# A hybrid decoder layer on eight cores: new places and PSUM banks for all engines' steps in a tile

## The chip, the cores and the metric

The kernel runs on the 8 cores of one Trainium2 chip, each core with its own share of the batch and no exchange between them. The metric is the device time in microseconds (us) of the slowest core, the median of the runs. Engines: TensorE (PE; PEld is its weight load), VectorE (DVE), ScalarE (ACT), GpSimd (POOL), and SyncE (SP), which only issues transfers.

## The reference

```python
D_MODEL, BATCH, SEQ = 1024, 16, 2048          # D_FF = 2816, DEPTH = 1
...
mod = c_act @ ada_w[l] + ada_b[l]
sh1, sc1, g1, sh2, sc2, g2 = ...
u = rms_norm(h, norm_mix_pre[l]) * (1.0 + sc1) + sh1
y = hybrid_mixer(u, ...)
h = h + g1 * rms_norm(y, norm_mix_post[l])
u = rms_norm(h, norm_ffn_pre[l]) * (1.0 + sc2) + sh2
y = conv_ffn(u, ffn_w_up[l], ffn_conv_w[l], ffn_w_down[l])
h = h + g2 * rms_norm(y, norm_ffn_post[l])
```

`hybrid_mixer` projects u once and splits the columns: a sliding-window attention (8 query heads, 2 key/value heads, window 128, sinks, relative bias), and a gated DeltaNet (4 heads of 128; a short causal conv on q, k and v, normed q and k, a decay per head, the delta rule in chunks of 64, which needs a triangular solve per chunk and carries a state from chunk to chunk). Each branch is projected to 1024 columns, multiplied by a sigmoid gate (more columns of the same projection), the two are added, and one output projection follows. `conv_ffn` is an MLP with a causal conv of width 3 between the up-projection and gelu(gate) * value. Input and output are float32; weights go through TensorE as bfloat16.

## The kernel before

Each core has 2 sequences of 4 tiles of 512 tokens: tiles 0 to 7, with a tile in 4 blocks b of 128 tokens. What is to be done for a tile is cut into named steps, and a step is a generator on each engine that has a part in it. The names, with the lines of the kernel before: `xA.b`, `xB.b`, `xT.h.k`: square and norm of x, its scaling, and the transposes (ACT L1259, POOL L1937, DVE L1569, PE L945). `q`, `k`, `v`, `cvP`, `cvN`, `z`: the projections (PE L963, L1008) and the conv of DeltaNet's columns; `cd`, `cf`: coefficients of the two convs at the start of a tile on GpSimd (L1906). `ss`: GpSimd's norms of q and k, with their powers (L1958, L1959, L1962). `at.b.n`: attention of block b (PE L1028 to L1054). `dn.b.n.j`: DeltaNet of block b, where n = 0 to 22 runs over gate matmuls (n = 1, PE L1082; its exponential is ACT L1407, the gate product POOL L1977, the decay products POOL L1982 and L1987, and F with its product Fp ACT L1413 and POOL L1993), the solve (PE L1106 to L1120, with ACT L1421 and DVE L1765 copying U out of PSUM) and the state's update (PE L1130 to L1156, ACT L1424, POOL L2016). `ma.n`, `md.n`: a branch's projection with its gate (PE L1171; DVE L1792). `wo.b`: the output projection; `pw`, `pr.pw`, `y.pw`, `po.pw.b`: its norm and the residual's addition (POOL L2034); `pnA.b`, `pnB.b`, `pnT.k`: square, power and scaling, and transposes for the MLP (ACT L1285, POOL L1941, DVE L1597, PE L953). `up.n.0` and `.1`, `ge`, `hi`: the up-projection with conv and gelu; `dw`: the down projection; `var.p2`, `pr.p2`, `y.p2`, `po.p2.b`: its norm and addition (DVE L1822, POOL L2034). `ada` and `adal`: the modulation vectors and the loads of ada_w for them (POOL L1871). `ld`: a weight unit into one of the four buffers of the ring `wring` (`wr0` to `wr3`), by GpSimd's queue with a cast (L1866) at its first use or two, after which it is kept as bfloat16 in DRAM (`wsc_*`) and loaded by SyncE.

No scheduler decides at run time. Tables of numbers, `PLACES_OF` with a place in a steady tile for each step and engine, and `HEAD_OF` with places of their own for tiles 0 and 1, are sorted by engine, and each engine runs its steps in that order, waiting on semaphores for what others make:

```python
_x1, _b1 = _head.get(f"{_t}:{_name}", (_x + _t * PERIOD, _b))
...
ORDER = {eng: [f for _, f in sorted((x, f) for f, x in at.items())] for eng, at in AT.items()}
```

A word is `name@banks=place`, the banks (0 to 7) being those of PSUM into which a step of TensorE writes; `PERIOD` is 274.2. A place is no time that is waited for, only a key to sort by. As places of tile t + 1 overlap those of tile t, attention and DeltaNet of the next tile run between the matmuls of the MLP of this one. The order of weight units in the ring, and so the order of their loads, follows from TensorE's order (`UNITS`, `_add_transfers`). A step that takes a bank waits for the readers of what was in it.

Of the kernel before, what the change touches and what calls it, by code (L numbers as in the profile page):

```python
# [153 lines left out]
ada.2@614=-641.706 xT.0.0@2=-297.891 xT.0.1@1=-297.248 xT.0.2@7=-295.720 xT.0.3@1=-293.876 xT.1.0@5=-261.758 xT.1.1@4=-261.156 xT.1.2@6=-260.727  # L154
xT.1.3@4=-258.182 q.0@5=-235.490 v.0@4=-231.033 q.1@5=-229.598 v.1@7=-228.910 q.2@1=-228.714 q.3@0=-225.449 cvP.0@7=-220.569 cvP.1@6=-219.024 cvP.2@4=-219.002
k@5=-216.792 cvP.3@2=-212.400 cvP.4@5=-210.344 cvP.5@0=-209.608 cvP.6@6=-206.391 cvP.7@3=-205.766 cvP.8@4=-191.103 z.0@3=-190.483 cvN.0@2=-190.335
cvP.9@0=-189.513 z.1@1=-189.404 cvP.10@3=-189.326 cvN.1@6=-188.062 cvP.11@7=-186.413 z.2@6=-185.941 at.0.0@6=-179.284 z.3@7=-178.688 at.0.1@0=-177.877
cvN.2@6=-177.062 at.0.2@0=-169.182 cvN.3@5=-167.917 cvN.4@7=-167.038 at.0.3@6=-166.943 cvN.5@5=-165.410 at.1.0@2=-161.394 at.0.4@1=-160.117 cvN.6@5=-158.851
at.0.5@2=-158.836 cvN.7@1=-158.418 at.1.1@6=-158.096 dn.0.0.0=-155.814 at.1.2@3=-155.375 at.0.6@7=-155.272 at.1.3@1=-155.104 at.2.0@4=-154.103 dn.1.0.0=-153.515
at.1.4@5=-153.027 dn.0.1.0=-152.400 at.2.1@6=-151.991 at.0.7@4=-151.963 dn.1.1.0=-151.190 dn.0.2.0=-150.833 at.1.5@6=-149.214 at.2.2@5=-148.891  # L160
dn.1.2.0=-147.609 at.2.3@4=-135.977 at.3.0@5=-134.337 dn.0.4.0=-129.613 at.1.6@3=-128.117 dn.1.4.0=-126.874 at.3.1@1=-125.623 dn.0.5.0=-118.825
dn.1.5.0=-116.840 dn.0.6.0=-113.756 dn.1.6.0=-109.997 dn.0.7.0=-109.933 dn.1.7.0=-108.712 dn.0.8.0=-108.328 dn.0.9.0=-107.693 ada.3@703=-106.633
dn.1.8.0=-106.132 ada.4@361=-105.455 dn.1.9.0=-104.453 dn.0.10.0=-103.757 dn.1.10.0=-103.405 dn.0.11.0=-95.514 dn.1.11.0=-94.017 dn.0.12.0=-89.463
dn.1.12.0=-88.367 dn.0.13.0=-85.743 dn.1.13.0=-81.441 dn.0.14.0=-81.364 dn.0.15.0=-80.719 at.1.7@1=-79.520 dn.1.14.0=-79.296 dn.0.16.0=-77.809 dn.1.15.0=-76.962
at.2.4@2=-75.019 at.2.5@7=-74.896 at.3.2@3=-74.330 dn.0.17.0=-73.727 at.2.6@2=-67.819 dn.0.18.0=-64.545 dn.1.16.0=-64.528 at.3.3@4=-64.483 dn.0.19.0=-61.430
# [2025 lines left out]
```

## Time and profile before

| | us |
|---|---|
| median of 3 runs | 2576.22 |
| their range | 2573.06 to 2867.74 |
| the profiled execution, its time | 2576.17 |
| its span on core 3, the slowest | 2574.6 |
| spans of the 8 cores | 2556.9 to 2574.6 |

Busy on core 3: TensorE 2240.5 us (87% of the span), VectorE 1637.5 (64%), ScalarE 1436.8 (56%), GpSimd 1270.6 (49%); the mean granted clock of TensorE is 0.933 to 0.939 on the eight cores. The profile is one execution on the slowest core. A row of a timeline begins with start and duration; in brackets stands how long the engine was idle before it and who ended that. The middle run of the three and the profiled execution are within 0.1 us, so a sum against the one holds for the other.

### The profile page before, as it was taken

To read this page: it belongs to the slowest core of one execution; us is meant where nothing else is said; L and a number is where in the kernel's file an instruction comes from. 1 tells how busy PE (TensorE), PEld (TensorE's weight loads), DVE (VectorE), ACT (ScalarE), POOL (GpSimd) and SP (SyncE) were. 2 spreads that over 40 slices of the span, in tenths; PEclk is the share of its full clock that TensorE was granted. 3 is DMA by queue.
4 is the path that set the end of the run, shared out by engine and by line. 5 is a ranking of instruction groups with operands and counts; after the bars stand their busy time and mean duration, and the time that the engine had idled before them with its cause. 6 is when DMAs were issued, how large, how long until landed. Compare 5 with 4: busy or idle time off the path is not lost.

```text
span 2574.6 us, 47980 instructions; the slowest of 8 cores (2556.9 to 2574.6 us)
## 1 busy us (share of the span) xinstructions
PE 2240.5 (87%) x14138; PEld 1204.6 (47%) x14138; DVE 1637.5 (64%) x3198; ACT 1436.8 (56%) x3216; POOL 1270.6 (49%) x1245
## 2 busy tenths in 40 slices
...
GB/s 182 167 54 62 115 140 59 107 132 182 213 96 173 198 183 213 121 163 191 162 107 118 124 144 165 108 120 140 180 88 127 126 157 132 113 107 119 131 150 88
DMA packets 60440, 351.26 MB, mean 136 GB/s; under 512 B 6899, under 2 KB 8092, under 8 KB 33308
## 3 DMA queue, kind: packets, MB, share of 16 engines
q1 hardware_dynamic: 46652, 257.69, 29.1%
...
q8 instruction: 123, 2.02, 0.3%
q14 instruction: 129, 1.06, 0.1%
...
## 4 chain that ended last, share of the span: by engine, by line
PE 66%; DVE 12%; issue 8%; DMA 6%; ACT 4%; POOL 2%; DVEq 1%; POOLq 0%; ACTq 0%; SPq 0%
PE ps L963 32%; PE ps L1221 11%; DMA wr<-wts 3%; PE ps L1198 2%; PE ps L1171 2%; PE ps L1008 2%; DVE ps L1680 2%; PE ps L1185 2%; DVE rA L1676 2%; PE ps L1106 2%; PE ps L945 1%; PE ps L1120 1%; PE ps L953 1%; PE ps L1116 1%; PE ps L1082 1%
## 5 line engine op out<-in xcount | busy, mean ns | idle before, releaser
L963 PE MATMUL ps<-uT,wr 128*128 128x512 bf16 x4928 | 1138.7, 382 | 27.4 <-DVE rA L1641 6.2
L963 PEld LDWEIGHTS ps<-uT,wr 128*128 128x128 bf16 x4928 | 469.5, 98 | 559.1 <-issue 60.7
L1221 PE MATMUL ps<-wr,rH 128*128 128x512 bf16 x1408 | 324.1, 379 | 0.5 <-DVE rF L1840 0.4
L2048 POOL TENSOR_TENSOR rF<-rF 128x511 f32<-128x511 f32 x176 | 223.0, 1269 | 140.3 <-DVE rF L1840 103.9
L2040 POOL TENSOR_TENSOR rH<-rF 128x512 bf16<-128x512 f32 x176 | 223.6, 1272 | 122.0 <-ACT rF L1493 113.6
L1641 DVE SCALAR_TENSOR_TENSOR rA<-ps,vec,rA 128x509 f32<-128x509 f32 (+2 forms) x288 | 211.9, 747 | 69.1 <-ACT hdn L1340 49.0
L1221 PEld LDWEIGHTS ps<-wr,rH 128*128 128x128 bf16 x1408 | 133.8, 98 | 140.0 <-issue 1.8
L1762 DVE TENSOR_TENSOR rN<-ps,mk 128x512 bf16<-128x512 f32 x192 | 130.1, 685 | 76.7 <-PE ps L1106 76.1
L2034 POOL TENSOR_TENSOR xh<-xh,rH 128x1024 f32<-128x1024 f32 x64 | 151.6, 2369 | 38.1 <-DVE rH L1819 31.8
L1479 ACT ACTIVATE rF<-ps,vec 128x510 f32<-128x510 f32 x176 | 121.9, 693 | 73.3 <-POOL rH L2040 43.0
L1831 DVE SCALAR_TENSOR_TENSOR rF<-ps,vec,rF 128x510 f32<-128x510 f32 x176 | 131.0, 744 | 44.0 <-ACT hff L1480 43.2
L1418 ACT ACTIVATE rN<-ps 128x512 bf16<-128x512 f32 x160 | 93.7, 601 | 111.8 <-PE ps L1116 111.8
L2022 POOL TENSOR_TENSOR rH<-rH 128x512 bf16<-128x512 f32 x64 | 73.8, 1154 | 166.4 <-DVE rH L1798 159.1
L1838 DVE SCALAR_TENSOR_TENSOR rF<-ps,vec,rF 128x510 f32<-128x510 f32 x176 | 130.8, 743 | 37.4 <-ACT rF L1488 37.1
L1484 ACT ACTIVATE rF<-ps,vec 128x510 f32<-128x510 f32 x176 | 121.8, 692 | 42.6 <-PE ps L963 41.5
L1835 DVE SCALAR_TENSOR_TENSOR rF<-ps,vec,rF 128x511 f32<-128x511 f32 x176 | 131.9, 750 | 18.4
L1372 ACT ACTIVATE rA<-rA,nm 128x256 bf16<-128x256 f32 (+1 forms) x256 | 126.3, 499 | 25.1 <-DVE nm L1682 21.6
L2012 POOL TENSOR_TENSOR rN<-rN,half 128x4 f32<-128x4 f32 x32 | 32.8, 1025 | 209.0 <-DVE rN L1782 208.9
L1198 PE MATMUL ps<-wr,rH 128*128 128x512 bf16 x512 | 124.9, 401 | 12.1 <-POOL rH L2022 3.3
L1488 ACT ACTIVATE rF<-ps,vec 128x511 f32<-128x511 f32 x176 | 123.6, 702 | 6.9 <-POOL rF L2048 6.9
L1339 ACT ACTIVATE rA<-ps,vec 128x509 f32<-128x509 f32 x96 | 66.0, 688 | 106.2 <-PE ps L963 106.1
L2027 POOL TENSOR_TENSOR por<-por,half 128x1 f32<-128x1 f32 x64 | 39.0, 610 | 148.0 <-DVE por L1809 84.2
...
## 6 DMA issues: line engine op xcount, KB each, us to landing
wr<-wsc_up SPq DMA_DIRECT2D x61, 1024.0 KB, 5.0
wr<-wts POOLq DMA_DIRECT2D x54, 1024.0 KB, 13.0
wr<-wsc_dn SPq DMA_DIRECT2D x22, 1024.0 KB, 5.0
...
```

Of the source, the lines that this page charges most:

```text
L963: i = mm(out=p, lhsT=wu[:, kc, c0:c0 + 128], rhs=uT[t % 2][:, kc, :], start=kc == 0, stop=kc == KC - 1)
L1198: i = mm(out=p[:, 512 * hf:512 * hf + 512], lhsT=m1[:, kc, blk(b)], rhs=wo_[:, kc, :], start=kc == 0, stop=kc == KC - 1)
L1221: i = mm(out=p, lhsT=hidT[:, fc, blk(b)], rhs=wd[:, f, :], start=fc == 0, stop=fc == NPAIR - 1)
L1372: i = fn(out=P[:, h, 0:nk], in_=sc[i_ % 2][:, e, 0:nk], func=AF.Exp, bias=nm[g % 2][:, h:h + 1], accum_out=den[g % 2][:, h:h + 1])
L1641: stt(out=acc[:, c % 2, sh:T], in0=p[:, 0:T - sh], scalar=vc(V_DNC, jt * 12 + c), in1=acc[:, c % 2, sh:T], op0=ALU.mult, op1=ALU.add).then ...
L1762: tt(out=S["Z"], in0=pb(f"y{l}"), in1=mk[:, l, :].unsqueeze(1).to_broadcast([128, 4, 128]), op=ALU.mult).then_inc(*VD.up(f"z{l}"))
L1831: stt(out=acc[:, 0, 2:T], in0=p[:, 0:T - 2], scalar=vc(V_FFC, pr), in1=acc[:, 0, 2:T], op0=ALU.mult, op1=ALU.add).then_inc(*V_up.up("g0"))
L1835: stt(out=acc[:, 0, 1:T], in0=p[:, 0:T - 1], scalar=vc(V_FFC, 44 + pr), in1=acc[:, 0, 1:T], op0=ALU.mult, op1=ALU.add).then_inc(*V_up.up(" ...
L1838: stt(out=acc[:, 1, 2:T], in0=p[:, 0:T - 2], scalar=vc(V_FFC, NPAIR + pr), in1=acc[:, 1, 2:T], op0=ALU.mult, op1=ALU.add).then_inc(*V_up.u ...
L2034: tt(out=xh[:, b, :], in0=xh[:, b, :], in1=yt[n % 2], op=ALU.add).then_inc(*G_po.up("x"))
L2040: tt(out=hidT[:, pr, :], in0=ffp[pr % 3][:, 0, :], in1=ffp[pr % 3][:, 1, :], op=ALU.mult).then_inc(*G_hid.up("h"))
L2048: tt(out=acc, in0=acc, in1=fft[pr % 2][:, 1:T], op=ALU.add).then_inc(*G_up.up("v"))
```

## The change

Only the two tables change, and `HEAD_OF` gets words for tile 7. All code from `def _words` on is the same, 102 lines further down (a line Lx of before is Lx+102 after). Each engine runs the same steps. In the sorted orders, 1212 of TensorE's 1988 steps stand at another index (by 1.1 places on average, 10 at most), 1394 of ScalarE's 1878 (1.9, 39), 1402 of VectorE's 1877 (2.0, 89), 877 of GpSimd's 1084 (3.0, 53) and 166 of SyncE's 307 (at most 9). 664 of 1218 assignments of banks differ. The diff is some 700 lines of numbers; of GpSimd's words for tile 0, the first lines, and the first words for tile 7:

```diff
-0:xA.1=-1130.117 0:cd=-467.307 0:adal.2=-433.875 0:adal.3=-432.100 0:xA.3=-354.724 0:xA.0=-351.588 0:cvS.0=-332.826 0:cvS.1=-325.834 0:cvS.2=-294.738
...
+0:xA.1=-1095.522 0:cd=-490.466 0:adal.3=-479.714 0:xA.3=-371.494 0:cvS.0=-355.989 0:cf=-334.833 0:adal.2=-310.882 0:cvS.1=-288.159 0:cvS.2=-275.692
...
+7:cd=1532.439 7:xA.0=1570.553 7:xA.1=1611.592 7:xA.2=1644.386 7:xA.3=1649.587 7:cvS.0=1704.303 7:cvS.1=1716.528 7:cvS.2=1723.420 7:cvS.3=1731.352
```

GpSimd in tile 0, where it issues the loads of ada_w for two modulation vectors (`adal.2` into rF, `adal.3` into rH) and the load of weight unit z into wr1; before:

```order
L1906 TENSOR_TENSOR cdn<-hdn,vec 128x12
L1871 DMA rF<-ada_w 128x4096 x2
L1871 DMA rH<-ada_w 128x4096 x2
L1866 DMA wr1<-wts 128x4096
L1951 TENSOR_TENSOR rA<-dqk 128x512 x3
L1937 TENSOR_TENSOR pnr<-pnr,half16 128x1
L1919 MEMSET hff 128x88
```

The same place after:

```order
L2008 TENSOR_TENSOR cdn<-hdn,vec 128x12
L1973 DMA rH<-ada_w 128x4096 x2
L1968 DMA wr1<-wts 128x4096
L2053 TENSOR_TENSOR rA<-dqk 128x512
L2021 MEMSET hff 128x88
L2031 TENSOR_TENSOR cff<-hff,vec 128x44
L2032 TENSOR_TENSOR ctmp<-hff,vec 128x44
L2034 TENSOR_TENSOR cff<-cff,ctmp 128x44
L2035 TENSOR_TENSOR cff<-hff,vec 128x44
L1973 DMA rF<-ada_w 128x4096 x2
```

The pair of loads into rF went from before wr1's load to behind it, with a conv step and the MLP conv's coefficients between.

VectorE in a steady tile, at the attention branch's projection `ma` of tile 4, where x of tile 5 is scaled (`xB.5.3`, into xnb1), the gate product of `ma.4.0` writes rH, and U is copied (rN); before:

```order
L1564 TENSOR_SCALAR pnr<-pnss 128x1
L1762 TENSOR_TENSOR rN<-ps,mk 128x512
L1569 TENSOR_SCALAR xnb1<-xnb1,pnr 128x1024
L1809 TENSOR_SCALAR por1<-p2ss 128x1
L1792 SCALAR_TENSOR_TENSOR rH<-rH,ps 128x512
L1765 CAST rN<-ps 128x512
```

The same place after, where L1894 is the gate product, L1671 the scaling and L1911 the variance (`var.p2.3`) that `pr.p2.3` needs:

```order
L1894 SCALAR_TENSOR_TENSOR rH<-rH,ps 128x512
L1864 TENSOR_TENSOR rN<-ps,mk 128x512
L1671 TENSOR_SCALAR xnb1<-xnb1,pnr 128x1024
L1911 TENSOR_SCALAR por1<-p2ss 128x1
L1894 SCALAR_TENSOR_TENSOR rH<-rH,ps 128x512
L1867 CAST rN<-ps 128x512 x2
```

The first gate product went from two behind the scaling to two ahead of it.

GpSimd in a steady tile, between the output projection of tile 4 and the transposes of its normalized rows: the power of `pr.pw.3`, `ss.5`, DeltaNet's gate product (L1977), the residual's addition (L2034) and the power of `pnA.4.3` (L1941), then the decay products (L1982, L1993); before:

```order
L2027 TENSOR_TENSOR por1<-por1,half16 128x1
L1958 TENSOR_TENSOR rinv<-ssc,half16 128x16
L1959 TENSOR_TENSOR pcol<-ssc,half16 128x16
L1962 TENSOR_TENSOR pcol<-pcol,bcol 128x16
L1977 TENSOR_TENSOR rN<-cst,rN 128x512
L2034 TENSOR_TENSOR xh<-xh,rH 128x1024
L1977 TENSOR_TENSOR rN<-cst,rN 128x512
L1941 TENSOR_TENSOR pnr<-pnr,half16 128x1
L1982 TENSOR_TENSOR rN<-dqk,rN 128x512
L1993 TENSOR_TENSOR rN<-rN,pcol 128x512
```

The same place after (L2136 the addition, L2079 the gate products, L2089 and L2095 the decay products, L2043 the power of `pnA.4.3`):

```order
L2129 TENSOR_TENSOR por1<-por1,half16 128x1
L2060 TENSOR_TENSOR rinv<-ssc,half16 128x16
L2061 TENSOR_TENSOR pcol<-ssc,half16 128x16
L2064 TENSOR_TENSOR pcol<-pcol,bcol 128x16
L2136 TENSOR_TENSOR xh<-xh,rH 128x1024
L2079 TENSOR_TENSOR rN<-cst,rN 128x512
L2089 TENSOR_TENSOR rN<-dqk,rN 128x512
L2079 TENSOR_TENSOR rN<-cst,rN 128x512
L2095 TENSOR_TENSOR rN<-rN,pcol 128x512
L2043 TENSOR_TENSOR pnr<-pnr,half16 128x1
```

The addition went ahead of the first gate product, and the power behind both decay products.

## Rows read from the trace of the kernel before

**Rows 1.** The chain that ended last, by engine.

```profile
PE 66%; DVE 12%; issue 8%; DMA 6%; ACT 4%; POOL 2%; DVEq 1%; POOLq 0%; ACTq 0%; SPq 0%
```

**Rows 2.** By stretch: length; PE, PEld, DVE, ACT, POOL busy; clock; DMA share; GB/s.

```profile
1313.00:1600.00 287.00, 270.63 (x1765) 148.07 (x1763) 202.77 (x397) 178.28 (x404) 153.22 (x147) 0.96 0.39 133
...
1567.00:1613.00 46.00, 36.50 (x229) 20.77 (x227) 35.25 (x75) 31.09 (x76) 27.43 (x23) 0.78 0.35 126
...
2340.00:2575.00 235.00, 183.87 (x895) 87.08 (x893) 101.30 (x181) 93.92 (x199) 103.58 (x83) 0.89 0.37 123
```

**Rows 3.** Transfers issued in 85:88 and 95:96 (KB, us to landing); TensorE's timeline.

```profile
rH<-ada_w POOLq DMA_DIRECT2D x2, 1024.0 KB, 28.7
...
wr<-wts POOLq DMA_DIRECT2D x1, 1024.0 KB, 29.1
...
124.57 6.25 PE L1008 MATMUL ps<-wr,uT 128*128 128x512 bf16 x16 [3.74 <-DMA wr<-wts]
```

**Rows 4.** ScalarE's timeline, tile 0.

```profile
215.20 1.06 ACT L1259 ACTIVATE jk<-xnb 128x1024 bf16<-128x1024 f32 x1 [8.07 <-DMA xnb<-x]
216.26 0.58 ACT L1421 ACTIVATE rN<-ps 128x512 bf16<-128x512 f32 x1
```

**Rows 5.** GpSimd's timeline, before the transposes of pn in tile 0.

```profile
418.20 0.22 POOL L1906 TENSOR_TENSOR cdn<-hdn,vec 128x12 f32<-128x12 f32 x1
...
420.86 0.55 POOL L1941 TENSOR_TENSOR pnr<-pnr,half 128x1 f32<-128x1 f32 x1
```

**Rows 6.** Timelines of four engines, tile 4, between wo and the transposes of pn.

```profile
1593.51 2.90 POOL L1958 TENSOR_TENSOR rinv<-ssc,half 128x16 f32<-128x16 f32 x1
...
1600.66 2.34 POOL L2034 TENSOR_TENSOR xh<-xh,rH 128x1024 f32<-128x1024 f32 x1
...
1606.59 2.02 PE L1082 MATMUL ps<-cst,gcol 128*128 128x128 f32 x8
...
1606.82 0.63 ACT L1413 ACTIVATE rN<-rN 128x512 f32<-128x512 f32 x1
1608.76 0.60 ACT L1407 ACTIVATE rN<-ps 128x512 f32<-128x512 f32 x1 [1.30 <-PE ps L1082]
...
1609.30 1.06 ACT L1285 ACTIVATE jk<-xh 128x1024 bf16<-128x1024 f32 x1
...
1610.93 0.56 POOL L1941 TENSOR_TENSOR pnr<-pnr,half 128x1 f32<-128x1 f32 x1 [3.68 <-DVE pnr L1588]
...
1611.65 1.51 DVE L1597 TENSOR_SCALAR rF<-xh,pnr 128x1024 f32<-128x1024 f32 x1
...
1612.57 1.49 POOL L1993 TENSOR_TENSOR rN<-rN,pcol 128x512 f32<-128x512 f32 x1
```

**Rows 7.** Timelines of three engines at the scaling of x, steady tiles.

```profile
586.08 0.75 DVE L1569 TENSOR_SCALAR xnb<-xnb,pnr 128x1024 f32<-128x1024 f32 x1 [0.80 <-POOL pnr L1937]
...
904.17 2.69 DVE L1569 TENSOR_SCALAR xnb<-xnb,pnr 128x1024 f32<-128x1024 f32 x1
...
1472.27 2.15 DVE L1822 SCALAR_TENSOR_TENSOR rH<-rF,por,g2w 128x512 f32<-128x512 f32 x1
...
1475.06 0.75 DVE L1822 SCALAR_TENSOR_TENSOR rH<-rF,por,g2w 128x512 f32<-128x512 f32 x1
...
1477.20 2.35 POOL L2034 TENSOR_TENSOR xh<-xh,rH 128x1024 f32<-128x1024 f32 x1
...
1477.34 2.86 DVE L1569 TENSOR_SCALAR xnb<-xnb,pnr 128x1024 f32<-128x1024 f32 x1 [0.20 <-POOL pnr L1937]
...
1480.24 0.67 DVE L1792 SCALAR_TENSOR_TENSOR rH<-rH,ps 128x512 bf16<-128x512 f32 x1
...
1481.06 0.38 PE L1120 MATMUL ps<-rN 128*128 128x128 bf16 x4 [2.42 <-DVE rH L1792]
...
2054.36 2.76 DVE L1569 TENSOR_SCALAR xnb<-xnb,pnr 128x1024 f32<-128x1024 f32 x1 [0.20 <-POOL pnr L1937]
```

**Rows 8.** TensorE's timeline, tail.

```profile
2372.51 0.59 PE L1156 MATMUL ps<-identb,rN 128*128 128x128 bf16 x4 [4.42 <-POOL rN L2016]
```

More of the change, by code:

```diff
@@ L153 @@
     "PE": """
[L154 to L165, printed above, removed]
@@ L182 @@
-dw.1.2.1=269.980 dw.1.2.2=276.062 dw.1.2.3=279.640 ada.5@345=700.618
+ada.2@422=-717.806 xT.0.0@2=-299.376 xT.0.1@7=-298.954 xT.0.2@7=-294.064 xT.0.3@0=-290.861 xT.1.0@5=-263.396 xT.1.1@4=-261.730 xT.1.2@6=-260.148
+xT.1.3@5=-258.312 q.0@5=-234.795 v.0@4=-233.500 q.1@5=-230.600 v.1@7=-229.753 q.2@5=-228.339 q.3@6=-227.418 cvP.0@7=-225.429 cvP.1@0=-221.620 cvP.2@4=-219.033
+k@2=-217.743 cvP.3@7=-214.902 cvP.4@5=-213.129 cvP.5@0=-212.397 cvP.6@6=-209.448 cvP.7@3=-206.283 cvP.8@5=-197.098 cvP.9@7=-191.375 cvP.10@3=-191.209
@@ new lines @@
+0:cvP.10@3=-197.022 0:z.1@6=-192.325 0:cvP.11@0=-189.257 0:cvN.3@3=-179.676 0:at.0.0@4=-176.786 0:dn.0.0.0=-170.848 0:at.0.1@2=-162.044 0:at.0.2@6=-160.949
+0:cvN.4@3=-152.703 0:z.2@5=-152.442 0:cvN.5@3=-149.634 0:at.0.3@7=-143.808 0:cvN.6@2=-141.872 0:at.0.4@4=-140.079 0:at.1.0@1=-138.032 0:at.0.5@7=-131.539
+0:at.1.1@6=-127.131 0:at.1.2@5=-125.279 0:z.3@3=-124.757 0:cvN.7@4=-112.658 0:at.0.6@6=-112.152 0:dn.1.0.0=-108.351 0:at.1.3@6=-106.007 0:at.0.7@4=-105.350
+0:ada.2@172=-99.542 0:at.2.0@6=-97.329 0:at.1.4@5=-95.215 0:dn.0.1.0=-94.928 0:at.2.1@4=-94.911 0:dn.1.1.0=-94.654 0:at.1.5@7=-94.169 0:dn.0.2.0=-93.912
```

655 lines of the change are left out of this document (381 added, 274 removed).

## The prediction

> **What bounds the kernel now.** I read the chain of waits first, then the busy time by stretches, then the timelines of all five engines with the two orders beside them. The chain [rows 1] gives TensorE 66% of the span and VectorE 12%, the rest to transfers, issue and ScalarE. No engine computes less or more after the change: the same 1988 steps of TensorE, 1878 of ScalarE, 1877 of VectorE, 1084 of GpSimd and 307 of SyncE stand in other places. So only the time in which TensorE stands (or runs at the lower clock) can change. In tile 4's period of 287 us it is busy 270.63 us [rows 2], so 16 us are idle, and six full tiles carry 98 us at most. The worst stretch is 1567 to 1613, where the out-projection of tile 4 ends and its normalization runs beside attention and DeltaNet of tile 5: 36.50 us busy of 46, at a granted clock of 0.78 against the period's 0.96 [rows 2]. The tail, 2340 to 2575, is busy 183.87 us of 235 [rows 2]: mostly DeltaNet's serial chain of tile 7, which has no other tile beside it. What is to be seen is that the idle time is spread in small waits, each ended by one instruction on another engine that stood behind something it did not need. A new order can win only those. I therefore looked, for each wait of TensorE over 2 us, whether the step that ended it now stands earlier, and what stands before it instead.
>
> **Head, weight unit z.** The last transfer of the head for which TensorE waits is a 1 MB weight unit: issued just after 95, landed 29.1 us later, at 124.4 [rows 3]. GpSimd's queue had issued four 1 MB loads of ada_w ahead of it; the pair into rH took 28.7 us to land [rows 3], so they were served one after another, the four pieces and z in about 39 us from 85, or 6.5 to 8 us each. TensorE waited 3.74 us for it at 124.57 [rows 3]. After the change only the pair into rH stands ahead; rF's pair goes behind z, a cast step and the memsets. Two pieces less ahead are 13 us: z lands near 111. TensorE's projection z.0 stands, in the new order, behind cvP.8 to 11 and cvN, so it arrives ready. I take 2.8 of the 3.74 us, since a wait of its followers takes about one of it. The worst end: the later rF pair is wanted by ada.2 and the clock's state differs, 6 us lost; the best: 5 won. **−2.8 (−5 to +6).**
>
> **Tile 0, the square of x for tile 1.** ScalarE's square waited 8.07 us for its transfer at 215.20, and DeltaNet's 0.58 us copy of U stood right behind it at 216.26 [rows 4], with TensorE's next matmul of the chain behind that. After the change the copy stands ahead, as do five other DeltaNet and attention steps; the square now stands ahead of the copy of the state, which then waits in its turn, but for a transfer that is by then landed or nearly so. Of the 8 us the chain gets back the part that no other wait fills. I take a third: **−2.6 (−8 to 0).**
>
> **Tile 0, post stage.** The power for the last block's norm ran at 420.86, behind the conv preparation that began at 418.20 [rows 5], 2.7 us; now it stands ahead. Against it, one step of that preparation's consumers starts later on VectorE. **−2 (−11 to +1).**
>
> **Six times: from the out-projection to the transposes of pn.** Before, GpSimd runs ss.t+1 (1593.51, with its two instructions of 2.90 us [rows 6]), then DeltaNet's first gate product, then the 2.34 us add of the residual at 1600.66; ScalarE's square of the last block starts at 1609.30, behind exponentials that waited for TensorE's gate matmuls of 1606.59 (2.02 us); GpSimd's power follows at 1610.93, VectorE's scaling at 1611.65, and only then the transposes [rows 6]. After: the add stands ahead of the gate product (1.04 us earlier); the square ahead of one attention step, two DeltaNet steps and pnB.2; TensorE's gate matmuls ahead of two attention steps. Against it the power now stands behind q's decay product and Fp on GpSimd, and Fp waits for ScalarE's F (1606.82, 0.63 before). Stepping through the new order with these durations moves the transposes 2.8 us forward. I take 1.5, as TensorE fills part of what is won with work that it did in the gap anyway: 6 × −1.5 = **−9 (−17 to +10.5).** The upper end is rival 3.
>
> **Five times: the gates of the attention branch.** At 1477.34 VectorE's scaling of x for tile 5 took 2.86 us, beside GpSimd's add of 1477.20 (2.35 us); the same instruction took 0.75 us at 586.08, and 2.69 to 2.86 us in all five steady tiles from 904.17 to 2054.36 [rows 7]. Behind it stood the gate product at 1480.24, which frees the PSUM bank for which TensorE's matmul at 1481.06 had waited 2.42 us [rows 7]. That is the clearest wait of the steady tile. After: the gate product stands ahead of the scaling. The adds stay behind pr.p2.3, which now needs a VectorE step queued behind the scaling, so add and scaling no longer meet. The scaling then takes 0.75 us, 2.1 less, and the transposes of x could start at 1479.1 for 1481.5: 5 × −2.4 = **−12 (−21 to 0)**, the far end if the busier TensorE also has a higher clock there, the near one if another bank is late next. The Trainium skill, "SBUF — State Buffer", section "Who interferes with whom", says that such a scaling with both its ends in SBUF can take a port pair shared with GpSimd, and that whoever issues first holds it for the whole instruction; the trace agrees, 0.75 against 2.86 us [rows 7], and without the rule (were the 2.86 us the engine's own) the reordering of the gate product alone would be left of this term.
>
> **Tail.** In tile 7 a gate matmul pair moves between DeltaNet's last inner steps, where it can cover some 1.5 us, a third of a wait such as the one below; but on GpSimd one step of sub-block 2 moves into sub-block 3's chain, and TensorE already waits 4.42 us for GpSimd there, at 2372.51 [rows 8]. The down projection's first steps move in between up's last ones, where TensorE stands without gaps: nothing. **−1 (−3 to +2).**
>
> **Costed at nothing:** the 664 other banks (each take waits for what the new order has freed; a late one shows as TensorE waiting for ScalarE or VectorE inside up), the moves within up, hi and ge of two places or less, hidden by up's own matmuls, which leave no gaps there; if that cover were gone, GpSimd's two steps per pair of up would be late next. SyncE's loads follow TensorE's order, so they move with it.
>
> **Sum:** −2.8 −2.6 −2 −9 −12 −1 = −29.4 us. The profiled execution took 2576.2 us, span 2574.6 and 1.6 around it, the median of the runs the same 2576.2. So 2576.2 − 29.4 = **2546.8 us**, −1.1%. A measurement of this kernel tells about 2% (51.5 us) from no change.
>
> **Rivals.** *1. The waits come back elsewhere.* VectorE and TensorE have a next-latest wait behind each one removed; if the six- and five-fold terms give half or nothing, −8.4 −(0 to 10.5) us: 2558 to 2576. For it: the chain has many releasers, and both terms rest on one late instruction each. Against: the new order moves several steps of the same chain together. *2. Clock.* In 1567 to 1613 the granted clock is 0.78; at full speed the 46 us would hold 10.1 us less [rows 2]. If half of that came back per tile as the stands shrink, 6 × −5 = −30 more: 2517. For it: the low clock stands exactly where TensorE is idle 9.5 us. Against: a stand that only moves leaves it. *3. Slower.* One mechanism: GpSimd's power now behind Fp. If TensorE's gate matmuls still end at 1608.61, then the exponential 0.60 [rows 6], pnB.2 of 1.06 (priced by the like square at 1609.30), F 0.63, Fp 1.49 (1612.57), the power 0.56 and some 0.1 of a hop at each give 1613.4 for VectorE's scaling, against 1611.65 [rows 6]: +1.75 × 6 = +10.5, with all other terms lost 2587. It decides if the gate matmuls come less than 1.75 us earlier; three attention steps fewer stand ahead of them, each shorter than their own 2.02 us, so it is near. *4. A port meets elsewhere.* VectorE's y.p2 (L1822) took 2.15 us at 1472.27 beside such an add [rows 7] and 0.75 at 1475.06, after which the add had not yet begun [rows 7]. In the new order the last y of a tile can meet the two adds that now go back to back: 5 × +1.4 = +7, 2553.8. By the skill's same section, an instruction of VectorE with two inputs in SBUF contends with a GpSimd instruction that reads it. *5. The waits do not end by what I named,* and the order changes nothing: 2576.
>
> **How the numbers follow.** Forecast (2535 to 2560) 0.40; rival 1 0.21; rival 2 0.15; rival 3 0.14; rival 4 0.07; rival 5 0.03. The range 2515 to 2588 takes in the clock case and the slower case. Faster by over 2% means under 2524.7: most of rival 2 and a corner of the forecast, 0.10. Slower by over 2% means over 2627.7, more than rival 3 gives: 0.03. Within 2%: 0.87.
>
> **What would show it.** Right: the scaling at 0.75 us in the five steady tiles and no wait of TensorE for rH there; a period of 282 to 284 us for 287; z.0 without a wait near 113; no U copy behind an 8 us wait in tile 0. Wrong: the scaling still near 2.8; TensorE's wait before the transposes of pn as long or longer with GpSimd's power as releaser; new waits over 2 us in up by bank. What would break the whole sum is a stretch that I took as gapless and that is not, up and its 22 pairs above all.

## The result and the profile after

The changed kernel took 2614.61 us, median of 4 runs, against 2575.24 for the kernel before: a ratio of 1.0144, 95% interval [1.0119, 1.0168]. (Ratios leave out runs in which one die stood at a visibly lower clock, for both kernels.) So it is slower by 1.4%, some 37 us; 2546.8 was predicted, with 2515 to 2588 as range. The profiled execution took 2616.31 us, with a span of 2614.8 us on core 1 (2592.9 to 2614.8 on the eight cores, granted clocks 0.934 to 0.939).

The page after: busy time of each engine, and the chain that ended last.

```profile
PE 2257.3 (86%) x14138; PEld 1200.5 (46%) x14138; DVE 1628.0 (62%) x3198; ACT 1462.1 (56%) x3238; POOL 1263.7 (48%) x1245
...
PE 64%; issue 10%; DVE 10%; ACT 6%; POOL 5%; DMA 4%; DVEq 0%; POOLq 0%; ACTq 0%; SPq 0%
```

The same lines of before are its busy row, here, and [rows 1].

```profile
PE 2240.5 (87%) x14138; PEld 1204.6 (47%) x14138; DVE 1637.5 (64%) x3198; ACT 1436.8 (56%) x3216; POOL 1270.6 (49%) x1245
```

Two things stand out. TensorE runs the same 14138 instructions and is busy 16.8 us longer (2257.3 − 2240.5); the rest of the 40.2 us between the two spans is time in which it stands. And ScalarE has 22 instructions more, 25.3 us of busy time. They are table loads: 88 for 66, where functions of different tables alternate more often (such a load, 1283 ns in each row below, stands ahead of a function of another table than the last).

**Where the time went.** A span alone can't say it. I took, on each of the eight cores of both traces, the start of the first TensorE instruction of each stage, averaged over the cores, and subtracted before from after (us):

| tile | `ma` | `wo` | `pnT` | `dw` |
|---|---|---|---|---|
| 0 | −2.2 | −1.3 | −4.5 | +14.6 |
| 1 | +20.6 | +20.0 | +20.1 | +29.7 |
| 2 | +34.5 | +35.7 | +35.9 | +40.3 |
| 3 | +42.3 | +38.9 | +40.0 | +38.0 |
| 4 | +39.0 | +34.8 | +33.9 | +33.2 |
| 5 | +33.0 | +29.4 | +28.1 | +26.7 |
| 6 | +28.1 | +27.5 | +28.9 | +33.7 |
| 7 | +39.2 | +39.9 | +39.0 | moved |

At the end it is +37.4. (`dw.7` stands earlier because its first steps were moved in between those of `up`; the tail as a whole gives 1.6 us.)

Tile 0 reaches its MLP 4.5 us early. From there to its down projection, the stage `up` of tile 0 beside attention and DeltaNet of tile 1, 19.1 us are lost, half of the whole. Another 5.5 go between dw.0 and pnT.1, 15.8 to pnT.2 and 4.1 to pnT.3. From there to pnT.5 11.9 come back, and from pnT.6 to pnT.7 10.1 are lost. By stages the picture is simpler: the seven stretches from pnT.t to ma.t+1, in which the MLP of tile t runs, lose 25.1, 14.4, 6.4, −1.0, −0.9, 0.0 and 10.3 us, 54.3 in all (33.8 of them in `up`, from pnT to dw, and 20.5 behind it), and everything else together wins 17.

The stretch of the largest loss after (from pnT.0 to dw.0), two longer ones with it, and the tile that corresponds to [rows 2]: length; PE, PEld, DVE, ACT, POOL busy; clock; DMA share; GB/s.

```profile
417.50:543.80 126.30, 106.78 (x678) 57.29 (x676) 88.00 (x178) 87.05 (x192) 71.94 (x72) 0.94 0.42 76
...
418.00:759.00 341.00, 287.37 (x1754) 152.59 (x1753) 203.64 (x390) 180.34 (x394) 164.94 (x164) 0.92 0.66 140
...
759.00:1076.00 317.00, 278.57 (x1758) 147.25 (x1757) 203.67 (x399) 187.02 (x410) 164.35 (x168) 0.95 0.63 154
...
1368.00:1650.00 282.00, 271.12 (x1760) 146.75 (x1757) 200.99 (x397) 180.78 (x404) 150.75 (x143) 0.97 0.39 135
1607.00:1651.00 44.00, 36.09 (x229) 20.01 (x227) 32.62 (x72) 31.92 (x79) 26.75 (x23) 0.84 0.23 88
```

The same stretches before (the tile and its worst piece are in [rows 2]), and behind them `up` of tile 4 before:

```profile
423.90:530.50 106.60, 98.73 (x667) 54.27 (x665) 82.69 (x172) 83.60 (x189) 69.05 (x65) 0.99 0.47 81
...
424.00:742.00 318.00, 278.85 (x1762) 149.50 (x1761) 201.86 (x395) 178.48 (x395) 165.03 (x159) 0.95 0.70 148
742.00:1037.00 295.00, 270.96 (x1740) 145.96 (x1738) 200.91 (x395) 179.93 (x403) 161.86 (x165) 0.96 0.68 169
...
1612.20:1709.30 97.10, 94.60 (x637) 50.75 (x634) 83.59 (x168) 80.58 (x191) 65.51 (x65) 1.00 0.31 112
```

The tile from 1368 takes 282 us for 287: what the prediction spoke of did happen. But `up` of tile 0 takes 126.3 for 106.6 with nearly the same matmuls. TensorE stands 11.6 of those 19.7 us longer (19.5 for 7.9), and is busy 8.1 longer (106.78 for 98.73), at a granted clock of 0.94 for 0.99. The ratio of the mean clocks would account for 5.3 of the 8.1 (98.73 × 0.99/0.94 is 104.0), an estimate, as a mean over the stretch is not the clock under each matmul, and the 11 matmuls more for one or two; so the stands come with a lower clock, which is paid on top of them.

What TensorE waits for there is no single thing. The eight largest of its rows in the view of waits, after (who waited, for whom: us in total, times, longest):

```profile
PE ps L1208 <- ACT rN L1520: 2.6, 4, 1.0
PE ps L1139 <- DVE rF L1942: 2.3, 1, 2.3
PE ps L1065 <- DVE nm L1784: 2.2, 1, 2.2
PE ps L1055 <- DVE rF L1699: 2.1, 1, 2.1
PE ps L1065 <- DVE rF L1942: 1.9, 3, 1.2
PE ps L1218 <- ACT hff L1582: 1.9, 1, 1.9
PE ps L1222 <- DVE rF L1937: 1.5, 1, 1.5
PE ps L1065 <- DVE rF L1937: 1.4, 2, 0.8
```

The same view before has three rows in which TensorE waits for a step that makes nothing it reads:

```profile
PE ps L963 <- ACT hff L1480: 1.8, 1, 1.8
...
PE ps L963 <- DVE rF L1835: 1.5, 1, 1.5
...
PE ps L963 <- DVE rF L1840: 0.3, 1, 0.3
```

L1065 (before: L963) is up's matmul, L1139 attention's transpose, L1208, L1218 and L1222 the solve of DeltaNet, L1942 and L1937 VectorE's part and L1582 ScalarE's part of the conv of up's columns. Five of the eight rows are waits for that conv, three of them by attention or DeltaNet: for a bank of PSUM that the conv has still to read. With the two smaller rows of that kind (1.0 and 0.6 us) and the third of the eight, 12.8 of TensorE's 19.2 us of waits from pnT.0 to dw.0 on core 1 are waits for a bank, against 3.6 of 7.8 before on core 3. None is longer than 2.3 us.

### The profile page after: what moved, and what is told of

It reads as the page before. It is cut to its first block, busy times and chain, and to the rows that moved or that the text cites. A ratio compares the mean times of both kernels' runs of the same rounds, so it can differ in the third digit from the quotient of the medians.

```text
span 2614.8 us, 48043 instructions; the slowest of 8 cores (2592.9 to 2614.8 us)
## 1 busy us (share of the span) xinstructions
PE 2257.3 (86%) x14138; PEld 1200.5 (46%) x14138; DVE 1628.0 (62%) x3198; ACT 1462.1 (56%) x3238; POOL 1263.7 (48%) x1245
## 4 chain that ended last, share of the span: by engine, by line
PE 64%; issue 10%; DVE 10%; ACT 6%; POOL 5%; DMA 4%; DVEq 0%; POOLq 0%; ACTq 0%; SPq 0%
PE ps L1065 32%; PE ps L1323 9%; PE ps L1300 4%; PE ps L1287 2%; DMA wr<-wts 2%; PE ps L1110 2%; PE ps L1273 2%; PE ps L1208 1%; PE ps L1055 1%; PE ps L1218 1%; PE ps L1047 1%; PE ps L1012 1%; PE ps L1222 1%; DMA rN<-selc 1%; DMA xnb<-x 1%
## 5 line engine op out<-in xcount | busy, mean ns | idle before, releaser
L1065 PE MATMUL ps<-uT,wr 128*128 128x512 bf16 x4928 | 1147.1, 383 | 26.3 <-DVE rF L1937 4.2
L1065 PEld LDWEIGHTS ps<-uT,wr 128*128 128x128 bf16 x4928 | 470.5, 99 | 560.7 <-issue 66.3
L2136 POOL TENSOR_TENSOR xh<-xh,rH 128x1024 f32<-128x1024 f32 x64 | 151.0, 2364 | 33.7 <-DVE rH L1921 25.3
L1474 ACT ACTIVATE rA<-rA,nm 128x256 bf16<-128x256 f32 (+1 forms) x256 | 126.4, 498 | 41.6 <-DVE nm L1784 36.3
L1937 DVE SCALAR_TENSOR_TENSOR rF<-ps,vec,rF 128x511 f32<-128x511 f32 x176 | 132.0, 750 | 18.7 <-DVE rF L1935 0.5
L1968 POOL DMA_DIRECT2D wr<-wts x82 | 48.5, 592 | 142.0 <-PE ps L1065 58.8
## 6 DMA issues: line engine op xcount, KB each, us to landing
wr<-wts POOLq DMA_DIRECT2D x54, 1024.0 KB, 10.5
```

What stands on the lines that cost most here:

```text
L1065: i = mm(out=p, lhsT=wu[:, kc, c0:c0 + 128], rhs=uT[t % 2][:, kc, :], start=kc == 0, stop=kc == KC - 1)
L1474: i = fn(out=P[:, h, 0:nk], in_=sc[i_ % 2][:, e, 0:nk], func=AF.Exp, bias=nm[g % 2][:, h:h + 1], accum_out=den[g % 2][:, h:h + 1])
L1937: stt(out=acc[:, 0, 1:T], in0=p[:, 0:T - 1], scalar=vc(V_FFC, 44 + pr), in1=acc[:, 0, 1:T], op0=ALU.mult, op1=ALU.add).then_inc(*V_up.up(" ...
L2136: tt(out=xh[:, b, :], in0=xh[:, b, :], in1=yt[n % 2], op=ALU.add).then_inc(*G_po.up("x"))
```

## Experiments

All kernels of this section hold both sets of tables. Each engine runs the steps of one version up to a count, then those of the other that aren't done yet; a bank goes with TensorE's part. The counts are the steps done at the cuts (None: all that are left), and BEFORE and AFTER name the orders. `_move` and `_back` put one step ahead of or behind another, or behind the step that it followed before. The expectations call their theories by letters; below they are told in words.

**1. Which part of the program costs it.** The head alone:

```diff
-    (lambda: AFTER, {'PE': None, 'ACT': None, 'DVE': None, 'POOL': None, 'SP': None}),
+    (lambda: AFTER, {'PE': 241, 'ACT': 218, 'DVE': 236, 'POOL': 119, 'SP': 11}),
+    (lambda: BEFORE, {'PE': None, 'ACT': None, 'DVE': None, 'POOL': None, 'SP': None}),
```

> The new orders and banks up to TensorE's first transpose of pn in tile 0, the old ones from there. Theory A (the change gains in the head and in steady tiles and loses in the mixed stages of tiles 1 to 3, each where the two traces part): the transposes came 6.4 us earlier, so about 2569 for 2575. Theory B (ScalarE's extra table loads, 22 x 1.28 us, are what costs): 15 loads there before and after, so no change from them and 2575 or a little less. My prediction's own head terms: -7.4, so 2568.

1.0012 [1.0000, 1.0025]. The 4.5 us that the trace of the whole change shows gained at pnT.0 are not to be seen in the time of a kernel that has only the new head. The trace of this one has +1.4 us at pnT.0 and +9.9 at pnT.1: behind the cut, steps in the old order lose 8.5 us. Either the state that the new head leaves costs something, or the cut does; no run tells them apart.

From pnT.0 to pnT.3, that is the MLPs of tiles 0 to 2 with attention and DeltaNet of tiles 1 to 3:

```diff
+    (lambda: BEFORE, {'PE': 243, 'ACT': 223, 'DVE': 238, 'POOL': 122, 'SP': 11}),
+    (lambda: AFTER, {'PE': 984, 'ACT': 925, 'DVE': 936, 'POOL': 551, 'SP': 116}),
+    (lambda: BEFORE, {'PE': None, 'ACT': None, 'DVE': None, 'POOL': None, 'SP': None}),
```

> The old orders up to tile 0's transposes of pn, the new ones until tile 3's, the old ones from there. Theory A: the traces part by 50 us in this stretch, so about 2625 (2612 to 2630). Theory B: 34 table loads for 26 there, 8 x 1.28 = 10 us, so about 2585.

1.0138 [1.0113, 1.0162]: alone nearly the whole loss, though less than the 50 us expected (some 36).

From pnT.3 to pnT.6:

```diff
+    (lambda: BEFORE, {'PE': 984, 'ACT': 923, 'DVE': 938, 'POOL': 550, 'SP': 118}),
+    (lambda: AFTER, {'PE': 1725, 'ACT': 1624, 'DVE': 1635, 'POOL': 923, 'SP': 251}),
+    (lambda: BEFORE, {'PE': None, 'ACT': None, 'DVE': None, 'POOL': None, 'SP': None}),
```

> The old orders up to tile 3's transposes of pn, the new ones until tile 6's, the old ones from there. Theory A: the new steady order is 10.6 us shorter over these three tiles in the traces, so about 2564.5, 0.4% faster. Theory B: 30 table loads for 22, 8 x 1.28 = 10 us longer, 2585.

1.0005 [0.9977, 1.0034]: neither the gain that I had summed nor a loss. Its trace has −7.8 us at pnT.5 and −8.8 at wo.6, but −4.1 at pnT.6 and −3.5 at the end: half of what is won is given back between wo.6 and pnT.6, right ahead of the second cut. Cuts at the transposes often have such a price: from wo to pnT this kernel loses 2.8 us at its first cut too, and the six kernels below whose new order begins at pnT.0 lose 3.5 to 4.1 us from wo.0 to pnT.0, for 0.4 where it begins later.

From pnT.6 to the end:

```diff
+    (lambda: BEFORE, {'PE': 1736, 'ACT': 1634, 'DVE': 1642, 'POOL': 924, 'SP': 253}),
+    (lambda: AFTER, {'PE': None, 'ACT': None, 'DVE': None, 'POOL': None, 'SP': None}),
```

> The old orders up to tile 6's last transpose of pn, the new ones with the places of the last tile from there. Theory A: the mean of the cores lost 10 us from there to the end (5 to dw.6, 5 to ma.7, the rest level), so about 2585 (+0.4%). My prediction's own tail term: -1, so no difference.

1.0055 [1.0039, 1.0072], with −3.8 us at pnT.6, +5.6 at dw.6 and +11.5 at ma.7: once more the loss begins inside an `up`. The four parts add up to 2.1% where the whole costs 1.4%: the cuts have the price told above, and delays may cover each other.

**2. Table loads.** In the changed kernel, the steps of ScalarE that make the tables alternate go elsewhere, in twelve moves:

```diff
+for _t in range(2, 7):
+    _move(("cvS", _t, 0), behind=("g", _t))
+_move(("ge", 1, 15), behind=("at", 2, 3, 3))
+_move(("ge", 1, 21), ahead_of=("es", 2, 3))
+for _t in range(3, 7):
+    _move(("ge", _t - 1, 0), behind=("es", _t, 2))
+_move(("ge", 6, 21), ahead_of=("dn", 7, 2, 1, 0))
```

> The changed kernel with ScalarE's order alone mended where it now goes from one function table to another and back: in tiles 2 to 6 the first silu of the conv behind the decay gate's exponential, one gelu in each of tiles 2 to 6 behind the exponentials of attention, one or two such pairs in tiles 2 and 7. About 16 of the 22 extra table loads go. Theory B: 16 x 1.28 = 20 us come back, 2594 for 2614.6. Theory A: the loads lie mostly beside other waits; less than 8 us come back, 2607 to 2615, or more is lost where a gelu now comes later.

1.0157 [1.0140, 1.0175], with 69 loads instead of 88. The view by lines counts them, after first, then this kernel (line, count, busy us, ns of one, idle before; L1595 and L1946 are gelu, L1474 and L1825 attention's exponential, L1454 and L1805 the silu of DeltaNet's conv):

```profile
L1595 ACT ACT_TABLE_LOAD x25 | 32.1, 1283 | 2.3 <-DVE rF L1937 1.9
L1474 ACT ACT_TABLE_LOAD x22 | 28.2, 1283 | 3.1 <-PE ps L1139 1.8 <-DVE nm L1784 0.9
L1454 ACT ACT_TABLE_LOAD x14 | 18.0, 1283 | 16.1 <-DVE rA L1743 12.9 <-POOL rN L2089 3.1
```

```profile
L1946 ACT ACT_TABLE_LOAD x18 | 23.1, 1283 | 2.2 <-DVE rF L2288 1.9
L1825 ACT ACT_TABLE_LOAD x17 | 21.8, 1283 | 3.0 <-PE ps L1490 1.8 <-DVE nm L2135 0.9
L1805 ACT ACT_TABLE_LOAD x10 | 12.8, 1283 | 4.6 <-POOL rN L2440 3.1 <-DVE rA L2094 1.4
```

The loads were the one item in which an engine does more than before, and the obvious suspect. 19 of them less, 24 us of ScalarE, returned nothing that can be measured. None of the moves touches `up` of tile 0, whose loads come below.

**3. `up` of tile 0 alone.**

```diff
+    (lambda: BEFORE, {'PE': 243, 'ACT': 223, 'DVE': 238, 'POOL': 122, 'SP': 11}),
+    (lambda: AFTER, {'PE': 339, 'ACT': 322, 'DVE': 330, 'POOL': 180, 'SP': 13}),
+    (lambda: BEFORE, {'PE': None, 'ACT': None, 'DVE': None, 'POOL': None, 'SP': None}),
```

> The new orders and banks only for the steps that stand between tile 0's transposes of pn and its first down projection (96 of TensorE's 1988 steps: up of tile 0 beside attention and DeltaNet of tile 1), the old ones before and after. Theory A (place by place): the eight cores' mean lost 19.1 us in this stretch, so 2594 for 2575 (+0.74%), and the loss stays to the end. Theory C (this stretch is late only because the new head hands it another state): no more than 5 us. ScalarE's table loads here are 2 more, 2.6 us, on either.

1.0071 [1.0046, 1.0096], with +14.5 us between pnT.0 and dw.0 (+2.2 to +16.7), most of which last to the end (+14.4). 96 of TensorE's 1988 steps carry half of the loss. One tile later, the new order only from pnT.1 to pnT.2:

```diff
+    (lambda: BEFORE, {'PE': 490, 'ACT': 454, 'DVE': 472, 'POOL': 273, 'SP': 34}),
+    (lambda: AFTER, {'PE': 737, 'ACT': 691, 'DVE': 703, 'POOL': 419, 'SP': 72}),
+    (lambda: BEFORE, {'PE': None, 'ACT': None, 'DVE': None, 'POOL': None, 'SP': None}),
```

> The new orders only from tile 1's transposes of pn to tile 2's, the old ones elsewhere. Theory A: the mean lost 15.8 us there in the changed kernel, so 2591, +0.6%. If the second mixed stage is late only because the first one was: under +0.2%.

1.0073 [1.0057, 1.0089]. These two give 1.44% together, the ratio of the whole; that they match exactly is chance, as each holds a cut, and the other parts (−4.5 to pnT.0, +5.5 from dw.0 to pnT.1, +4.1 to pnT.3, −11.9 to pnT.5, +10.1 from pnT.6 to pnT.7) are left out of it.

**4. What in `up` of tile 0.** Its GpSimd steps in the order of before:

```diff
-    (lambda: AFTER, {'PE': 339, 'ACT': 322, 'DVE': 330, 'POOL': 180, 'SP': 13}),
+    (lambda: AFTER, {'PE': 339, 'ACT': 322, 'DVE': 330}),
```

> As e5, but GpSimd keeps its old order: only TensorE, ScalarE and VectorE have the new one in the stretch. In the new order GpSimd's steps of DeltaNet stand up to 45 places from where they stood and it waits 38 us for VectorE in this stretch for 11 before. Theory D (GpSimd's order, behind which up's conv and product stand, is what jams): most of e5's loss goes, under +0.3%. Theory E (the loss is in TensorE's, ScalarE's and VectorE's orders): as e5 within 4 us.

1.0109 [1.0038, 1.0181]; the stretch costs 19.0 us instead of 14.5. GpSimd's moves are not what costs it; the loss stands without them. Two steps of ScalarE moved, which takes four table loads out (64 instead of 68):

```diff
+_move(("at", 1, 2, 3), ahead_of=("ge", 0, 0))
+_move(("es", 1, 2), behind=("ge", 0, 12))
```

> As e5, with two steps of ScalarE moved: the exponentials of at.1.2.3 ahead of the first gelu (they stand 17 steps later in the new order than in the old) and es.1.2 behind ge.0.12. That takes 4 table loads (5.1 us of ScalarE) out of the stretch. Theory B in this stretch alone (ScalarE's loads and its late exponential hold up's chain): 5 us or more of e5's loss come back. Theory E with the cause elsewhere: less than 3 us.

1.0053 [1.0031, 1.0075]; the stretch costs 10.0 instead of 14.5. The intervals of the two ratios overlap, but the mean span of the eight cores, which varies less than that of the slowest, decides: 2574.2 to 2578.9 us in the six runs of this kernel that its ratio rests on, 2580.7 and 2583.0 in the two of the one without the moves. So the two moves give back 4.5 to 6 of its 18 us. Whether by the loads or by the exponentials that now stand earlier is not separated.

Then the thirteen steps of the four engines that stood furthest from their old place in the stretch, each put back behind its old predecessor:

```diff
+_back("POOL", ('dn', 1, 0, 20, 0))
+_back("ACT", ('at', 1, 2, 3))
+_back("DVE", ('at', 1, 3, 6))
+_back("ACT", ('ge', 0, 9))
+_back("DVE", ('at', 1, 3, 2))
+_back("DVE", ('dn', 1, 1, 11, 0))
+_back("DVE", ('dn', 1, 1, 17, 0))
+_back("ACT", ('at', 1, 2, 2))
+_back("ACT", ('dn', 1, 1, 14, 0))
+_back("ACT", ('es', 1, 3))
+_back("ACT", ('ge', 0, 16))
+_back("PE", ('dn', 1, 1, 13, 0))
+_back("ACT", ('xA', 2, 1))
```

> As e5 (the new order in up of tile 0), with 13 of the stretch's steps put back behind their old neighbours: 7 of ScalarE (two of them take table loads away), 4 of VectorE, 1 of TensorE, 1 of GpSimd. None of them does more than 1 us by a count of who waits for whom. Theory F (the loss is a sum of many steps that each stand a place or two too late, not one misplaced step and no bank alone): two thirds of e5's loss come back, about +0.25% against before. If one step or the banks held it: as e5, +0.7%.

1.0069 [1.0053, 1.0085], the stretch +13.1: two thirds should have come back, so that theory falls. The two banks behind the longest bank waits:

```diff
+BANK["at", 1, 3, 2], BANK["at", 1, 3, 4] = 6, 5
```

> As e5 with two PSUM banks changed: the scores of at.1.3.2 in bank 6 for 1 (up.0.15.0 takes bank 1 three steps behind them and waits 2.1 us for VectorE's reading), the transposes at.1.3.4 in bank 5 for 1 (they wait 2.0 us for VectorE's reading of up.0.18.1). Theory G (bank collisions cost what TensorE is seen to wait): 4 us of the stretch come back, 8 cores' mean at dw.0 near +10.5 for +14.5. Theory H (VectorE and ScalarE are late anyway, and the wait moves to the next step): under 1.5 us.

1.0074 [1.0054, 1.0094], the stretch +15.1. TensorE's timeline of this kernel (core 0; start, duration, and in brackets the wait and its releaser; L1558 is the solve, L1496 attention, L2277 up's conv):

```profile
505.52 0.38 PE L1558 MATMUL ps<-rN 128*128 128x128 bf16 x4 [2.80 <-DVE rF L2277]
...
535.10 0.38 PE L1496 MATMUL ps<-identb,rA 128*128 128x128 bf16 x4 [1.46 <-DVE rF L2277]
```

The same wait for up's conv stands at another step and is 2.80 us long. That theory falls too. Its two halves:

```diff
+# first half
+    (lambda: AFTER, {'PE': 288, 'ACT': 265, 'DVE': 282, 'POOL': 146, 'SP': 13}),
+# second half
+    (lambda: BEFORE, {'PE': 289, 'ACT': 269, 'DVE': 280, 'POOL': 147, 'SP': 13}),
+    (lambda: AFTER, {'PE': 339, 'ACT': 322, 'DVE': 330, 'POOL': 180, 'SP': 13}),
```

> The new orders only from tile 0's transposes of pn to up.0.11.0, the old ones elsewhere. Theory I (the loss arises where TensorE's waits are seen, in the second half): +3 us at dw.0, total +0.1%. Theory J (the first half lets the elementwise engines fall behind and the second half shows it): over +8 us.

1.0028 [1.0015, 1.0042], stretch +3.7. That is more than the 0.1% expected; in its trace 4.1 us more are lost from wo.0 to pnT.0, at the cut.

> The new orders only from up.0.11.0 to tile 0's first down projection. Theory I: +11 us at dw.0, total +0.45%. Theory J: under +6 us.

1.0056 [1.0036, 1.0076], stretch +13.1. The second half carries most of it. From the end of the last matmul of the first half to dw.0, on core 4 of this kernel, then on core 3 before:

```profile
472.80:544.20 71.40, 56.30 (x364) 29.27 (x365) 46.75 (x96) 46.84 (x106) 39.92 (x37) 0.93 0.48 85
```

```profile
473.30:530.50 57.20, 50.07 (x367) 27.64 (x365) 43.15 (x91) 47.31 (x106) 40.36 (x39) 1.00 0.56 95
```

Before, TensorE has the whole clock there and stands 7.1 of 57.2 us. Now it stands 15.1 of 71.4, at a clock of 0.93, and with three matmuls less it is busy 6.2 longer. By the mean clocks 3.8 of the 6.2 would be the clock's (50.07 × 1.00/0.93 is 53.8), an estimate as above.

**5. The best of both.** The middle taken back:

```diff
+    (lambda: AFTER, {'PE': 241, 'ACT': 218, 'DVE': 236, 'POOL': 119, 'SP': 11}),
+    (lambda: BEFORE, {'PE': 984, 'ACT': 923, 'DVE': 938, 'POOL': 550, 'SP': 118}),
+    (lambda: AFTER, {'PE': None, 'ACT': None, 'DVE': None, 'POOL': None, 'SP': None}),
```

> The mirror of e2: the changed kernel with the old orders and banks in its middle, from tile 0's transposes of pn to tile 3's. Theory A (the stretches add up): the eight cores' mean lost 44.5 us there, so it should come down from 2614 to 2570 (2562 to 2578), no slower than the kernel before. If the loss were in how the new head or tail works with the rest, it would stay above 2590.

1.0043 [1.0026, 1.0060]: 1.0 of the 1.4% is back, where all of it was expected. Its trace stands at −0.2 us at pnT.0 and at +13.7 at pnT.3, so behind the new head the old orders lose some 14 us, more than the 8.5 to 10.5 of the first kernel above. The stretches don't simply add up. And only what won, from pnT.3 to the down projection of tile 5:

```diff
+    (lambda: BEFORE, {'PE': 984, 'ACT': 923, 'DVE': 938, 'POOL': 550, 'SP': 118}),
+    (lambda: AFTER, {'PE': 1574, 'ACT': 1491, 'DVE': 1490, 'POOL': 849, 'SP': 219}),
+    (lambda: BEFORE, {'PE': None, 'ACT': None, 'DVE': None, 'POOL': None, 'SP': None}),
```

> The old orders everywhere but from tile 3's transposes of pn to tile 5's first down projection, where the new steady order gained 11.3 us in the changed kernel and 9.5 us in e3 (there 4 were lost again behind it, in tile 6). Theory A: 2575 - 9 = 2566, -0.35% (-0.1 to -0.6%), a version that beats both. If the gain is always given back at the seam: no difference from 2575.

0.9987 [0.9974, 1.0000]: some 3.4 us faster than before by the slowest core, with an interval that reaches to no change, and less than the 9 expected; its trace has −6.8 us at the end. The mean span of the eight cores settles that it is faster: 2557.7 to 2563.1 us in eight runs, 2563.8 to 2570.6 in the thirteen of before beside them. It is the fastest version.

## Why the prediction was wrong, by its own steps

By stages (sums of the table above; us):

| stretches | forecast | measured |
|---|---|---|
| start to pnT.0 | −7.4 | −4.5 |
| ma to wo, tiles 2 to 6 (the gates and the scaling of x) | −12 | −10.6 |
| wo to pnT, tiles 1 to 6 | −9 | +0.5 |
| pnT.t to ma.t+1, t = 0 to 6 (the MLP) | 0 | +54.3 |
| ma.1 to wo.1, and ma.7 to pnT.7 | 0 | −0.8 |
| pnT.7 to the end | −1 | −1.6 |

**Steady tiles, the gates and the scaling of x (5 × −2.4): right in mechanism in three of the five tiles, and near in sum.** VectorE's timeline after, at the place that answers to [rows 7], with y.p2 (L1924, L1925) behind it:

```profile
1522.23 0.74 DVE L1671 TENSOR_SCALAR xnb<-xnb,pnr 128x1024 f32<-128x1024 f32 x1
...
1526.29 2.68 DVE L1924 SCALAR_TENSOR_TENSOR rH<-rF,por,g2w 128x512 f32<-128x512 f32 x1 [0.50 <-POOL xh L2136]
```

The scaling takes 0.74 us for 2.86, and TensorE's wait of 2.42 us is gone; the longest at this place is now 0.99 us. From ma to wo tiles 3, 4 and 5 win 3.3, 4.2 and 3.6 us, more than the 2.4 of the sum; tile 6 wins 0.7, and tile 2, where the scaling still takes 1.93 us, loses 1.2. But the meeting with GpSimd's add has moved to y.p2, 2.68 us for 0.75: the mechanism of rival 4, seen, with little harm. In tile 1, which has places of its own, the meeting costs far more. GpSimd, VectorE and TensorE in tile 1:

```profile
602.36 2.34 POOL L2136 TENSOR_TENSOR xh<-xh,rH 128x1024 f32<-128x1024 f32 x1
604.67 1.03 POOL L2099 TENSOR_TENSOR rN<-rN 128x512 bf16<-128x512 bf16 x1
605.66 1.15 POOL L2084 TENSOR_TENSOR rN<-dqk,rN 128x512 bf16<-128x512 bf16 x1
606.78 2.33 POOL L2136 TENSOR_TENSOR xh<-xh,rH 128x1024 f32<-128x1024 f32 x1
```

```profile
604.05 5.62 DVE L1671 TENSOR_SCALAR xnb<-xnb,pnr 128x1024 f32<-128x1024 f32 x1
```

```profile
611.95 1.30 PE L1047 MATMUL ps<-cst,xnb 128*128 128x128 f32 x5 [5.07 <-DVE rH L1925]
```

The scaling took 0.75 us at this point before [rows 7] and takes 5.62 now, to 609.7, 0.6 behind the end of GpSimd's run of four back-to-back instructions at 609.1. Behind it on VectorE stands y.p2, whose second half (L1925, 610.85 to 611.6) frees the bank for which TensorE waited 5.07 us. The Trainium skill, "SBUF — State Buffer", section "Who interferes with whom", says that in the modes of VectorE that use the port pair shared with GpSimd, whoever issues first holds it for the whole instruction, and the other is blocked. The trace agrees that VectorE is held, 5.62 us against 0.74, and shows it held for longer than one instruction: it came through only behind the last of the four.

**From wo to the transposes (6 × −1.5): wrong in the sum.** GpSimd's power and VectorE's scaling after, answering to [rows 6]:

```profile
1649.96 0.56 POOL L2043 TENSOR_TENSOR pnr<-pnr,half 128x1 f32<-128x1 f32 x1
```

```profile
1650.62 0.75 DVE L1699 TENSOR_SCALAR rF<-xh,pnr 128x1024 f32<-128x1024 f32 x1 [0.81 <-POOL pnr L2043]
```

From wo to pnT tiles 1 to 6 change by +0.1, +0.2, +1.1, −1.0, −1.3 and +1.4 us: 0.5 lost where 9 were to be won. Tile 4, from which I had read the step, is one of the two that won. The power does stand last, as rival 3 had it, but doesn't cost what that rival said (+1.75 a tile). The clock of this piece in tile 4 rose, 0.84 for 0.78 [rows 2]. Of the 6.1 us won from pnT.3 to pnT.4 and the 5.8 from there to pnT.5, this term and the last one hold 5.1 and 4.9, for −3.9 a tile in my sum; over all tiles they hold 10.1 for 21. I had read one tile and multiplied by five and six.

**Head and tile 0 (−7.4): −4.5 measured at pnT.0,** by another route in part. TensorE's timeline, where z.0 and then DeltaNet's first step stand, and ScalarE's at the square of x:

```profile
117.67 1.02 PE L1110 MATMUL ps<-wr,uT 128*128 128x512 bf16 x4 [2.86 <-DMA wr<-wts]
...
131.92 0.56 PE L1172 MATMUL ps<-gcol,cst 128*128 128x4 f32 x2 [3.78 <-ACT dvT L1454]
```

```profile
218.21 1.06 ACT L1361 ACTIVATE jk<-xnb 128x1024 bf16<-128x1024 f32 x1
...
220.43 0.60 ACT L1523 ACTIVATE rN<-ps 128x512 bf16<-128x512 f32 x1 [0.55 <-PE ps L1222]
```

z landed 7 us earlier (117.67 for 124.57 [rows 3]), where I had it 13 earlier; TensorE still waited 2.86 for it, and then 3.78 for ScalarE at a step that hadn't waited as long. The square no longer waits 8.07 us, and the copy of U waits 0.55. At wo.0 only 1.3 us were won, where these two terms were to give 5.4; the other 3.2 came from wo.0 to pnT.0, where the post stage was to give 2. With the head alone none of this reached the end (1.0012).

**Tail (−1): −1.6 from pnT.7 to the end.** TensorE's longest wait there is 3.94 us, for 4.42 [rows 8].

```profile
2415.84 0.59 PE L1258 MATMUL ps<-identb,rN 128*128 128x128 bf16 x4 [3.94 <-POOL rN L2118]
```

**"Costed at nothing": the step that failed.** I priced 664 other banks and the moves within `up`, `hi` and `ge` at zero, because up's own matmuls leave no gaps there. The last line of the prediction named `up` as what would break the sum. It did: +19.1 us in tile 0, +9.6 in tile 1, +4.4 in tile 2, +4.8 in tile 6 (pnT to dw), and behind it, from dw to the next tile's ma, 6.0, 4.8, 2.0 and 5.5 more. In `up` of tiles 3 to 5 the same kind of moves did win 0.7 to 2.0.

The premise could have been tested in the trace of before. It nearly holds for a steady tile, where TensorE stands 2.5 of 97.1 us of `up`, but not for tile 0, where it stands 7.9 of 106.6. Nor are the moves there "of two places or less": in `up` of tile 0, up's own steps on TensorE stand up to 5 places from where they stood.

That two other engines are nearly full doesn't explain it: in `up` of tile 0 VectorE is busy 78% and ScalarE 78% of the stretch before, in `up` of tile 4 86% and 83%, and that one won. What does go with the loss is where the tables changed most. In `up` of tile 0, 39 of 58 bank assignments differ, of tile 1 38 of 57, of tile 6 21 of 58, of each of tiles 2 to 5 12 of 57; the first three are the stretches in which a tile with places of its own (0, 1 and now 7) takes part, and TensorE's steps moved most there too, by 1.1 to 1.6 places on average for 0.9. The 4.4 us of tile 2 don't fit. This is a pattern in the tables and not an experiment. Small terms of unknown sign over 1200 moves are no zero; their bound belonged into the range.

**"No engine computes less or more": wrong.** ScalarE's steps are the same and their order costs 22 table loads more. It is a miss of mine, though by the run with 69 loads (1.0157) not the cause outside `up` of tile 0.

**The rivals.** None had this. Each spoke of a place that I had looked at; rival 3 was on the right side of zero by its sign alone. The upper end of rival 1, 2576, doesn't follow from its own terms either: 2576.2 − 8.4 is 2568.

**What stays open.** Which moves in the second half of `up` of tile 0 do it. Tried, each alone, and found not to be the main part: GpSimd's order, the thirteen steps moved furthest, two banks. Two moves of ScalarE are 4.5 of 14.5 us. Not tried is the obvious split of the rest: every splice took TensorE's order and the banks together (but for the two banks), so a kernel with the new orders and all the old banks of the stretch, or the reverse, would have told whether order or banks cost. What the runs allow but don't show is that there is no single move: many bank waits of 1 to 2 us add up, each ended by whatever happens to be last. Why the periods from pnT.3 and pnT.4 win and the one from pnT.2 loses, with the same places in the tables, is open as well; no run tested that.
